# Weights and decode states laid out by partition, the state turns taken off TensorE, and the last down half in two pieces

## What was changed

Seven things, all in one diff. (1) The host lays `w_in`, `w_out`, `w_gate` with `w_up`, and `w_down` out by partition, so that a load takes one contiguous stretch per partition; gate and up come by one load. (2) The retention states of decode, in and out, get the same layout. (3) Seven small tables come by one load. (4) The convolution state of decode comes turned already (`convT`), and the new ones go out as they stand in SBUF, so steps Z and V have no matmul, no bank and no copy out of PSUM. (5) `wdnA` and `wdnB` are held half by half. (6) The second half of the down product of the last tile, 512 columns, is done as two pieces of 256 columns. (7) For these columns DVE multiplies by the norm's gain before the scale is known, and ScalarE applies the scale and issues the second store; the work order around them is changed.

```diff
-        text += "D%d*2 " % g + "D{0} E{0} D{0} U{0} ".format(g) * (n - 1) + "E%d " % g
-    text += "U9"
+        if g < 9:
+            text += "D%d*2 " % g + "D{0} E{0} D{0} U{0} ".format(g) * (n - 1) + "E%d " % g
+    text += "D9*3 E9 D9 U9 D9 E9 U9 D9*2 E9 U9"
...
+def dcols(g, s, part):
+    if g == 9 and s == 2:
+        return (slice(0, 512), slice(512, 768), slice(768, 1024))[part]
+    return slice(part * 512, (part + 1) * 512)
...
# TensorE
-                elif stage == "Z":
-                    pe.wait_ge(sc_in, 16)
-                    bk, done = bank_for("z")
-                    for cc in range(4):
-                        ins = pe.matmul(bk[:, cc * 32:(cc + 1) * 32], lhsT=sc_tok[0:32, cc, :], rhs=identf[0:32, 0:32], ...)
...
-                elif stage == "V":
-                    nr = 32 if g == 4 else 2
-                    bk, done = bank_for(("v", g))
-                    pe.wait_ge(convT_done, 1 if g == 4 else 2)
-                    for cc in range(4):
-                        ins = pe.matmul(bk[0:nr, cc * 128:(cc + 1) * 128], lhsT=convT[:, cc, 0:nr], rhs=identf[:, :], ...)
...
# ScalarE
+                elif stage == "U" and T[k] == CLOSING:
+                    c = 2 * NT + CLOSING
+                    act.wait_ge(last_done, 2)
+                    act.wait_ge(rs_done[2], NT)
+                    act.activation(out=xr[3][:, 512:1024], in_=xr[3][:, 512:1024], func=AF.Copy,
+                                   scale=rstd[:, c:c + 1]).then_inc(last_done, 1)
+                    act.wait_ge(last_done, 3)
+                    act.dma_start(out=y_d[CLOSING * 128:(CLOSING + 1) * 128, 512:1024], in_=xr[3][:, 512:1024])...
...
# VectorE
                 elif stage == "Z":
-                    bk = filled(dve, "z")
-                    dve.wait_ge(const_in, 80)
-                    dve.tensor_copy(out=us[:, :, 0:2], in_=bk[:, 0:128].rearrange("p (b j) -> p b j", j=2)...)
+                    dve.wait_ge(sc_in, 16)
+                    dve.wait_ge(tab_in, 16)
+                    settle()
+                    mark(dve.tensor_copy(out=us[:, :, 0:2], in_=convT[:, :, :].rearrange("p c (b j) -> p (c b) j", j=2)))
...
+                    if g == 9 and s == 2 and half:
+                        drained(dve, ("d", g, s, half))
+                        dve.tensor_tensor(out=xr[3][:, c], in0=part, in1=gfb[:, c], op=ALU.mult).then_inc(last_done, 1)
...
# GpSimd's queue
             def load_w_in(blk, c0, c1):
-                pool.dma_start(out=w_in[blk][:, c0:c1, :],
-                               in_=w_in_d[c0 * 128:c1 * 128, blk * 512:(blk + 1) * 512].rearrange("(kc p) n -> p kc n", p=128)
+                pool.dma_start(out=w_in[blk][:, c0:c1, :].rearrange("p kc n -> p (kc n)"),
+                               in_=w_in_d[:, blk, c0:c1, :].rearrange("p kc n -> p (kc n)")
...
-                for tt, src in enumerate((w_gate_d, w_up_d)):
-                    pool.dma_start(out=gu[j][:, :, tt, :], in_=src[:, j * 256:(j + 1) * 256].rearrange("(kc p) n -> p kc n", p=128)
-                                   ).then_inc(gu_in[j], 16)
+                pool.dma_start(out=gu[j][:, :, :, :].rearrange("p kc tt n -> p (kc tt n)"),
+                               in_=w_gu_d[:, j, :, :, :].rearrange("p kc tt n -> p (kc tt n)")).then_inc(gu_in[j], 16)
...
# SyncE's queue
-                sp.dma_start(out=Rf[it % 2][:, :, :], in_=sr_d[b0:b0 + HB, h, :, :].rearrange("b d v -> d b v")
+                sp.dma_start(out=Rf[it % 2][:, :, :], in_=sr_d[h, it % 2]).then_inc(rf_in[it % 2], 16)
...
-                        for dst, src in ((sig[:, :, :], sig_d), (geps[:, :, :], geps_d)):
-                            sp.dma_start(out=dst, in_=src).then_inc(decay_in, 16)
-                        sp.dma_start(out=sc_tok[0:32, :, :], in_=sc_d.rearrange("b (c n) -> b c n", c=4)).then_inc(sc_in, 16)
-                        for dst, src in ((maskp[:, :], maskp_d), (masks[:, :], masks_d), (gngT[:, :], gngT_d),
-                                         (cwT[:, :, :], cwT_d), (m1c[:, :], m1_d)):
-                            sp.dma_start(out=dst, in_=src).then_inc(const_in, 16)
+                        sp.dma_start(out=tab[:, :], in_=tab_d).then_inc(tab_in, 16)
+                        sp.dma_start(out=convT[:, :, :], in_=sc_d).then_inc(sc_in, 16)
...
-                        sp.dma_start(out=convs_d, in_=convs_o[0:32, :, :].rearrange("p c n -> p (c n)")).then_inc(cvs_out, 16)
+                        sp.dma_start(out=convs_d, in_=convT[:, :, :]).then_inc(cvs_out, 16)
...
-                        sp.wait_ge(y_done, EO[t] + 2)
-                        sp.dma_start(out=y_d[t * 128:(t + 1) * 128, 512:1024], in_=xr[k][:, 512:1024]).then_inc(y_out[k], 16)
```

More of the change, by code:

```diff
@@ L1 @@
+import itertools
 import numpy as np
@@ L114, in dstep @@
 def dstep(g, k):
+    if g == 9 and k == 6:
+        return 2, 2
     return (k % 4, k // 4) if g == 0 else (k // 2, k % 2)
+def dcols(g, s, part):
+    if g == 9 and s == 2:
+        return (slice(0, 512), slice(512, 768), slice(768, 1024))[part]
+    return slice(part * 512, (part + 1) * 512)
 def ffn_range(g):
@@ L136, in _count @@
             tp["x", T[k]] = len(tp)
-        elif st == "Z":
-            b("z")
         elif st in HALF:
@@ L150, in _count @@
             b(("c", g) + cstep(g, k))
-        elif st == "V":
-            b(("v", g))
         elif st == "R":
@@ L233, in _const_tables @@
     return cs, sig, geps, mask_p, mask_s, m1, gam ** float(SEQ - HALF_POS), gam ** float(DEC_SEQ)
+TABLE = {"sig": NT * H, "geps": NT * H, "maskp": 128, "masks": 128, "gngT": 4, "cwT": 12, "m1c": DEC_PER}
 def build_program():
@@ L249, in build_program @@
     x_d = din("x", [NT * 128, D])
[L250 to L256, removed]
+    sc_d = din("sconv", [128, 4, 2 * DEC_PER])
+    sr_d = din("sret", [H, 2, HD, HB, HD])
+    w_in_d = din("w_in", [128, 7, 8, 512])
+    w_out_d = din("w_out", [128, 2, 8, 512])
+    w_gu_d = din("w_gu", [128, NGU, 8, 2, 256])
+    w_down_d = din("w_down", [128, 2, NFC, 512])
     g1_d = din("g1", [1, D])
@@ L259, in build_program @@
     gfb_d = din("gfb", [128, D])
-    gngT_d = din("gngT", [128, 4])
-    cwT_d = din("cwT", [128, 4, 3])
     cs_d = din("cs", [128, NT, 2, 64])
[L263 to L267, removed]
+    tab_d = din("tab", [128, sum(TABLE.values())])
     ident_d = din("ident", [128, 128])
     y_d = dout("y", [NT * 128, D])
[L271 to L274, removed]
+    convp_d = dout("convp", [128, 4, 2])
+    retp_d = dout("retp", [HD, H, HD])
+    convs_d = dout("convs", [128, 4, 2 * DEC_PER])
+    rets_d = dout("rets", [H, 2, HD, HB, HD])
     x2_s = dtmp("x2_s", [NT, 128, D], F32)
@@ L291, in build_program @@
         mhalf = sb(st, "mhalf", [4])
-        ss = sb(st, "ss", [3 * NT + 1])
+        ss = sb(st, "ss", [3 * NT + 2])
         ms = sb(st, "ms", [3 * NT])
@@ L315, in build_program @@
             cs = sb(mix, "cs_sb", [NT, 2, 64])
-            sig = sb(mix, "sig_sb", [NT, H])
-            geps = sb(mix, "geps_sb", [NT, H])
+            tab = sb(mix, "tab_sb", [sum(TABLE.values())])
             ra = [sb(mix, "ra%d" % i, [512]) for i in range(2)]
@@ L331, in build_program @@
             g2b = sb(mix, "g2b_sb", [D])
[L332 to L335, removed]
             bnst = sb(mix, "bnst", [H, 6])
@@ L340, in build_program @@
             gnmr = sb(mix, "gnmr", [H])
-            m1c = sb(mix, "m1c", [DEC_PER])
             halo = sb(mix, "halo", [4, 2])
             convT = sb(mix, "convT", [4, 32])
-            sc_tok = xs
+            convP = sb(mix, "convP", [4, 2])
+            at = dict(zip(TABLE, itertools.accumulate(TABLE.values(), initial=0)))
+            sig, geps, maskp, masks, gngT, cwT, m1c = (tab[:, at[n]:at[n] + TABLE[n]] for n in TABLE)
+            sig, geps = (part.rearrange("p (t h) -> p t h", h=H) for part in (sig, geps))
+            cwT = cwT.rearrange("p (c j) -> p c j", c=4)
             qs = qk_tok[:, 4, 0, :]
             ones = us[0:1, 0:13, :].rearrange("p b l -> p (b l)")[:, 0:128]
-            convs_o = Ccps
-            convp_o = u[:, 0:512].rearrange("p (c n) -> p c n", c=4)
             Tst = ra[0][:, :].rearrange("p (h v) -> p h v", h=H)
@@ L353, in build_program @@
         gu = [sb(ffn, "gu%d" % i, [8, 2, 256], BF16) for i in range(4)]
-        wdnA = sb(ffn, "wdnA", [NFA, D], BF16)
+        wdnA = sb(ffn, "wdnA", [2, NFA, 512], BF16)
         gu += [sb(ffn, "gu%d" % i, [8, 2, 256], BF16) for i in (4, 5, 6)]
@@ L360, in build_program @@
         gu += [sb(ffn, "gu%d" % i, [8, 2, 256], BF16) for i in (7, 8, 9, 10)]
-        wdnB = sb(ffn, "wdnB", [NFB, D], BF16)
+        wdnB = sb(ffn, "wdnB", [2, NFB, 512], BF16)
         gfb = sb(ffn, "gfb_sb", [D])
@@ L368, in build_program @@
         pT = st.enter_context(nc.psum_tensor("pT", [128, 8, 128], BF16))
-        id_in, g1_in, g2_in, gf_in, const_in = sem("id_in"), sem("g1_in"), sem("g2_in"), sem("gf_in"), sem("const_in")
```

(131 more changed lines are left out.)

## What the kernel has to compute

```python
h = rmsnorm(x, norm1_g)
q, k, v, g, bg, cg, xt = split(h @ w_in)            # w_in: 1024 x 3584
o, R_new = retention_chunkwise(rotary(q), rotary(k), v, ret_state)   # chunks of 128
o_ret = silu(g) * groupnorm(o) * ret_gn_g
u = cg * xt
ext = concatenate([conv_state, u], axis=1)          # two rows of state ahead of u
conv_y = sum(conv_w[j] * ext[:, j:j + L] for j in range(3))
conv_new = ext[:, L:]                               # the last two rows, an output
x = x + concatenate([o_ret, bg * conv_y], -1) @ w_out
h2 = rmsnorm(x, norm2_g)
x = x + (silu(h2 @ w_gate) * (h2 @ w_up)) @ w_down  # 1024 -> 2816 -> 1024
y = rmsnorm(x, norm_f_g)
# prompt: 8 x 2048 tokens, empty states; decode: 128 x 8 tokens, with states
```

## The kernel as it stood

| what | before |
|---|---|
| time, median of 3 runs | 834.62 us (833.76 to 834.63) |
| the profiled execution: its time | 835.1 us |
| its span on the slowest core (all cores) | 833.5 us (830.3 to 833.5) |
| PE busy | 800.2 us, 96% |
| DVE / ACT / POOL busy | 372.5 / 204.3 / 180.5 us |
| PE share of the chain that ended last | 84% |
| bytes moved by DMA, mean rate | 115.94 MB, 139 GB/s |
| packets: all, under 2 KB | 118090, 99907 |
| queue of GpSimd (weights): packets, MB | 37968, 26.74 |
| queue of SyncE: packets, MB | 75158, 74.95 |
| PE busy in 0 to 10 us, 10 to 60 us | 3.75 us, 42.57 us |
| PE busy in 60 to 400 us, 400 to 825.45 us | 328.40 us, 425.45 us |
| PE busy from 825.45 us to the end at 833.5 us | 0 us |

### Profiler output for the unedited kernel

How to read it: one execution, slowest core, us unless ns; L and a number is a source line. 1 busy time by engine, 2 the same in 40 slices (tenths; PEclk the granted TensorE clock), 3 DMA queues, 4 the chain that set the end, 5 groups by cost and what they waited for, 6 DMA issues and landing times.

```text
span 833.5 us, 13704 instructions; the slowest of 8 cores (830.3 to 833.5 us)
## 1 busy us (share of the span) xinstructions
PE 800.2 (96%) x4444; PEld 402.4 (48%) x4444; DVE 372.5 (45%) x704; ACT 204.3 (25%) x440; POOL 180.5 (22%) x291
## 2 busy tenths in 40 slices
PE   6899999899999999999999999999999999999996
PEld 2345545444444544444555554444444465564652
DVE  1635877976884687432322322222411422322323
ACT  4166234234232323121011011111211211211211
POOL 4643254545433443100110100000000100000001
PEclk9999999999999999999999999999999999999998
DMA  8999948668758879998898994650400130400301
GB/s 189 173 182 234 179 102 209 217 145 170 223 127 140 169 201 221 190 198 163 186 175 221 163 179 153 114 177 26 166 12 2 75 101 1 151 2 26 127 1 77
DMA packets 118090, 115.94 MB, mean 139 GB/s; under 512 B 45123, under 2 KB 99907, under 8 KB 118022
## 3 DMA queue, kind: packets, MB, share of 16 engines
q1 hardware_dynamic: 75158, 74.95, 34.1%
q0 software_dynamic: 37968, 26.74, 24.6%
q10 hardware_dynamic: 4896, 13.37, 4.2%
HBM read 95.84 MB, written 35.72 MB: 158 GB/s over the span
## 4 chain that ended last, share of the span: by engine, by line
PE 84%; DVE 4%; DMA 4%; issue 3%; POOL 2%; ACT 1%; DVEq 0%; ACTq 0%; POOLq 0%
PE pb L492 60%; PE pb L683 19%; DMA w_in<-w_in 4%; DVE Ccp L876 1%; PE pT L509 1%; POOL grstd L1105 1%; DVE hb L1033 1%; DVE u L951 1%; PE pS L534 1%; DVE Ccp L873 0%; PE pb L500 0%; PE pb L637 0%; DVE oT L867 0%; ACT junk L696 0%; PE pS L596 0%
## 5 line engine op out<-in xcount | busy, mean ns | idle before, releaser
L492 PE MATMUL pb<-h2T,gu 128*128 128x384 bf16 (+1 forms) x1760 | 326.2, 347 | 0.0
L492 PEld LDWEIGHTS pb<-h2T,gu 128*128 128x128 bf16 x1760 | 172.2, 98 | 151.8
L1039 DVE TENSOR_TENSOR aT<-pb,sgg 128x384 bf16<-128x384 f32 (+1 forms) x110 | 67.2, 611 | 229.6 <-PE pb L492 228.9
L819 ACT ACTIVATE sgg<-pb 128x384 bf16<-128x384 f32 (+1 forms) x110 | 58.6, 532 | 314.5 <-PE pb L492 311.9
L492 PE MATMUL pb<-h1T,w_in 128*128 128x512 bf16 x512 | 117.8, 379 | 3.9 <-ACT v_tok L748 1.9
L683 PE MATMUL pb<-wdnB,aT 128*128 128x512 bf16 x476 | 103.6, 379 | 0.0
L1091 POOL TENSOR_SCALAR ms<-ss 128x1 f32<-128x1 f32 x50 | 12.4, 248 | 389.9 <-ACT junk L696 389.4
L1046 DVE TENSOR_TENSOR xr<-pb,xr 128x512 f32<-128x512 f32 x68 | 47.0, 692 | 107.6 <-PE pb L683 107.6
L492 PE MATMUL pb<-w_in,h1T 128*128 128x512 bf16 x336 | 78.2, 379 | 3.8 <-ACT h1T L738 1.6
L492 PEld LDWEIGHTS pb<-h1T,w_in 128*128 128x128 bf16 x512 | 48.5, 98 | 59.6 <-issue 6.2
L683 PEld LDWEIGHTS pb<-wdnB,aT 128*128 128x128 bf16 x476 | 46.6, 98 | 55.8
(11 more groups left out here) (122 smaller groups left out, 591.8 us busy)
## 6 DMA issues: line engine op xcount, KB each, us to landing
xr<-x_s SPq DMA_DIRECT2D x34, 512.0 KB, 6.9
xr<-x SPq DMA_DIRECT2D x19, 512.0 KB, 5.2
x_s<-xr ACTq DMA_DIRECT2D x17, 512.0 KB, 4.4
x_s<-xr SPq DMA_DIRECT2D x17, 512.0 KB, 3.6
y<-xr SPq DMA_DIRECT2D x16, 512.0 KB, 2.9
xin<-x SPq DMA_DIRECT2D x14, 512.0 KB, 5.5
gu<-w_gate POOLq DMA_DIRECT2D x11, 512.0 KB, 8.8
gu<-w_up POOLq DMA_DIRECT2D x11, 512.0 KB, 13.5
```

The costliest lines, as they stand in the source:

```text
L492: ins = pe.matmul(bk[:, 0:N], lhsT=lhsT, rhs=rhs, start=(i == 0), stop=(i == len(chunks) - 1))
L819: act.activation(out=sgg[n % 2][:, 0:N], in_=bk[:, 0:N], func=AF.Silu).then_inc(free_sem(("f", g, fc, 0)), 1)
L1039: dve.tensor_tensor(out=aT[:, a_slot(g, fc), 0:N], in0=bk[:, 0:N], in1=sgg[FO[g, fc] % 2][:, 0:N], op=ALU.mult).then_inc(free_sem(("f", g, ...
```

## Timing with the edit

Slower: a run takes 2.1% more time than it did.

| what | before | after |
|---|---|---|
| median of the runs compared | 834.45 us (4 runs) | 851.43 us (4 runs, 850.55 to 853.33) |
| ratio, 95% interval | | 1.0208 (1.0187 to 1.0229) |
| profiled execution: span of the slowest core | 833.5 us | 851.7 us |
| PE busy on that core | 800.2 us | 804.0 us |
| PE not busy (span less busy) | 33.3 us | 47.7 us |

A forecast was written before the change was run, and what follows sets the result against it. The prediction took TensorE to bound the kernel, busy 800.2 of 833.5 us. Savings of 2.9 (state turns) + 1.1 (tail) + 0.8 (start) = 4.8 us take 834.6 to 829.8 us, range 827.2 to 832.2 us.

The forecast's parts named there:

- The likeliest case: Whole kernel: savings of 4.8 us, so 834.6 becomes 829.8 us; faster by over 0.2% was given 0.90.
- the start: First 60 us: contiguous weight loads cut the 2.1 us of waits for `w_in`; 0.8 us saved.
- The rival: Larger weight packets crowd out x loads: five tiles 1.2 us later each, 6 us added, about 836 us; slower: 0.05.
- The state turns: Three turns (Z and two V) leave TensorE's stream; worth 2.9 us together, as neighbours overlap a little.
- The first turn: Step Z in TensorE's stream, 1.07 us; without it TensorE comes to the `w_in` wait 1 us earlier.
- The other two: The two V turns in TensorE's stream: 1.06 us for the first, 1.0 us estimated for the second.
- The tail: Last matmul to end, 8.05 us: residual sum 0.3, square 0.2, parallel scaling about 0.6; 1.1 us saved.

## Looking back

### Why the prediction was wrong

**The main cause.** Laying `w_in` and `w_out` out by partition makes their load packets 8 KB where they were 1 KB, and through most of the first 100 us these loads and the loads of x share the same full DMA engines. With large weight packets the x loads get less of them: the fifth takes 20.7 us where it took 9.5. TensorE, which at that time waits more for x than for weights, stands still for up to 10.8 us at a stretch. With that layout as the only change, the kernel before went from 834.7 to 851.0 us; with the whole change but weight packets of 1 KB (a few spare bytes behind each stretch), it took 832.75 us. This much is shown.

The Trainium skill, "DMA: Bandwidth & Descriptors", section on queues, rings and completion order, says that each DMA engine takes turns between the queues that have work for it, a packet at a time. By that rule larger packets in one queue take share from the other, and the x loads of 8.9, 16.3 and 20.7 us at 1, 4 and 8 KB agree. The mechanism inside the engine is the page's; the runs show only the shares, and not that what the profile counts as a packet is what an engine moves in one turn.

**The likeliest case had the wrong sign for the start.** The step that failed: weight loads from contiguous memory would be more efficient while the DMA engines are full, so TensorE would wait 0.8 us less in the start. The first half holds (the weight queue's engine time fell from 205 to 159 us), but the gain went to the stream that TensorE hardly waited for. Before, its waits for the normed x came to 4.4 us and those for `w_in` to 2.1 us. Faster weight loads could give back 2.1 us at most; the x loads that paid for them cost many times that.

**The rival was named and priced too low.** That larger weight packets crowd the x loads out was named as the strongest way to end slower, with 1.2 us more for each of five tiles and about 836 us, and slower had a chance of 5%. The real delay was 11 us on one load, and four later ones took 14 to 16 us beside the last `w_in` and `w_out` loads. On the slowest core PE's time without work rose from 33.3 to 47.7 us, 14.4 us.

**A cost that was left out: the clock.** During the stop of 10.8 us the granted clock fell to 0.50 (1.2 GHz), and it stayed there for the first 5 us of work after it. The same followed the stops of 5.6 us at 92 us and of 3.5 us at 374 us, with some 3 us of work at 0.50 each. PE's busy time rose by 3.8 us though the state turns, some 3 us of work, were gone; so about 7 us (an estimate from these two) were paid in slower matmuls.

**Another that was left out: the feed-forward loads.** The prediction let DMA count only in the first 60 us, where TensorE waited for it, and took the later weight loads to bring nothing. It looked at who waits for them, not at what they displace. With them alone in whole stretches the kernel took 838.09 us, 5.3 us above the kernel with all weight packets small: a store of normed rows beside them took 16.12 us, where the longest before was 8.0 to 10.9 us by core, and held up VectorE and then TensorE for 4.8 us.

**The state turns, 2.9 us predicted.** With 1 KB packets this can be read without the crowding, as a mean of four cores. The first turn, 1.0 us, gave nothing: TensorE reached the decode gate's matmuls at 68.4 us in both kernels, since it then waited longer for `w_in` (at most 2.1 us on a core before, up to 4.8 us with it). The other two gave 1.1 us of 2.0 (270.5 to 269.4 us from the last of the gate's matmuls to the first down product). So they were worth about 1.1 us, not 2.9.

**The tail, 1.1 us predicted.** This step held. From the start of the last residual sum to the end it was 7.88 us before and is 6.60 us, 1.3 us less. The timeline of the kernel after shows the pieces:

```profile
845.10 0.42 DVE L1032 TENSOR_TENSOR xr<-pb,xr 128x256 f32<-128x256 f32 x1 [0.31 <-PE pb L668]
845.62 0.42 ACT L814 ACTIVATE junk<-xr 128x256 bf16<-128x256 f32 x1 [0.75 <-DVE xr L1032]
...
847.27 0.72 ACT L823 ACTIVATE xr<-xr,rstd 128x512 f32<-128x512 f32 x1 [1.14 <-POOL rstd L1158]
847.28 0.75 DVE L1045 SCALAR_TENSOR_TENSOR xr<-xr,rstd,gfb_sb 128x512 f32<-128x512 f32 x1 [1.22 <-POOL rstd L1158]
```

The sum went from 0.70 to 0.42 us, the square from 0.63 to 0.42 us, and both halves are scaled at once by two engines. The two small pieces cost TensorE nothing that can be read: from the first down product to the last, 429.5 us before against 429.6 us with 1 KB packets, as a mean of the same four cores.

Without the crowding, the good parts of the change add up to 1.1 + 1.3 = 2.4 us; the median with 1 KB packets fell by 2.0 us. So the forecast of 829.8 us would have been too low even then.

What stays open: whether the merged table load and the decode states by partition cost or bring anything by themselves was not tried; together they are inside the 832.75 us.

### What to carry to other kernels

Where two streams shared full DMA engines here, packet size acted as a priority: the larger the packets of the weights, the later x landed (8.9, 16.3, 20.7 us). Before making a load "efficient", look at which stream the compute engine waits for. For the other stream small packets can be the better choice, as the spare floats behind each stretch show (851.4 to 832.75 us at the same bytes); larger packets for the stream that is waited for were not tried. A load that nobody waits for can still displace a transfer that somebody does, as the store of 16.12 us shows.

### What the hardware showed that I had not expected

- How strongly the share follows the packet: the same 512 KB of x took 8.9, 16.3 and 20.7 us beside weight packets of 1, 4 and 8 KB.
- A tenth of the packets saved only 22% of the weight queue's engine time (205 to 159 us).
- A stop of 10.8 us on TensorE was followed by some 5 us of work at half clock: eight matmuls took 3.57 us there, and 1.89 us at the full clock.
